# Latent attention begun inside the recurrence's last tile, with norms, weights and filler moved

### What does this kernel compute?

```python
u = x @ w_in[l]
(cb, cc, ch, cg, cq, ckv, kpe, mg, rcols, rg) = _split(u, IN_SIZES)
y_conv = _short_conv_branch(cb, cc, ch, cg, conv_w[l])       # 512 wide, 3 taps
y_mla = _mla_branch(cq, ckv, kpe, mg, ...)                   # latent attention, 8 heads
y_rwkv = _rwkv7_branch(rcols, rg, ...)                       # recurrence, 8 heads of 64
mix = jnp.concatenate([y_conv, y_mla, y_rwkv], axis=-1)
x = _layer_norm(DEEPNORM_ALPHA * x + mix @ w_out[l], ln_g[l], ln_b[l])

def _mla_branch(c_q, c_kv, k_pe, gate, q_norm_g, w_uq, kv_norm_g, w_ukv, cos, sin):
    q = (_rms_norm(c_q, q_norm_g) @ w_uq).reshape(B, S, MLA_HEADS, QK_HEAD)
    q_nope, q_pe = q[..., :QK_NOPE], q[..., QK_NOPE:]
    kv = (_rms_norm(c_kv, kv_norm_g) @ w_ukv).reshape(B, S, MLA_HEADS, QK_NOPE + V_DIM)
    k_nope, v = kv[..., :QK_NOPE], kv[..., QK_NOPE:]
    q = jnp.concatenate([q_nope, _rope(q_pe, cos, sin)], axis=-1)
    k_pe = _rope(k_pe[:, :, None, :], cos, sin)
    ...
    o = _causal_block_attention(q, k, v)
    return o.reshape(B, S, MLA_DIM) * jax.nn.silu(gate)
```

### What was edited?

- The items after the recurrence's last raw tile are now ckv 0-1, cq 0-3, kpe, then the last four conv items mixed with the mg items; before, the four conv items stood before cq. The recurrence's walk now ends at the last tile's second conv item (`conv, l, 3, 1`) rather than at ckv.
- ckv, cq and kpe are taken, squared and normed during the last recurrence tile, in tiles of the recurrence that are free by then. GpSimd sums the squares, so that one matmul by ones for each norm is left of four and two. The rotation of kpe moves beside a conv item.
- Weights of the value products and of each pair are fetched in two halves, each as soon as its part of `small_w` is free; the first are fetched in the last recurrence tile's second half.
- The value products are put between the steps of the last group norm, with weaves. The meeting between recurrence and attention is gone for TensorE, GpSimd and SyncE.
- For each pair the rotary queries are projected and rotated first, and 5, 8, 8, 0 weaves stand before the pair's scores.
- Weaves after the L, AK and RB batches of each half are dropped (66 half-grains a tile, not 72).
- Conv taps have a queue of their own in VectorE, ahead of the other aside work.

```diff
-CONV_AT = (0, 3, 7, 11, 16)
+CONV_AT = (0, 3, 7, 11, 12)
+def late_items(conv, gates):
+    rest = conv[CONV_AT[-1]:]
+    return [*rest[0:2], *gates[0:2], rest[2], *gates[2:4], rest[3], *gates[4:]]
...
+        for n in range(2):
+            add(("ckv", l, n), 4, ("shifted", l, RWT - 1))
         for n in range(4):
-            add(("cq", l, n), 4, ("shifted", l, RWT - 1))
-        for n in range(2):
-            add(("ckv", l, n), 4)
+            add(("cq", l, n), 4)
         add(("kpe", l), 4)
-        for h in range(MLA_H):
-            add(("mg", l, h), 4)
+        for name in late_items(conv, [("mg", l, h) for h in range(MLA_H)]):
+            add(name, 4)
...
-                    next(V.aside, None)
+                    if next(V.taps, "none") == "none":
+                        next(V.aside, None)
...
+                if what == "done" and x.name[0] in ("cq", "ckv") and x.name[2]:
+                    kind, l, n = x.name
+                    Q.wait_ge(SR.after("c_square", *x.name))
+                    Q.wait_ge(GR.last())
+                    Q.tt(rs[kind], rs[kind], c_sq, ADD).then_inc(*GR.step("c_squares", *x.name))
...
-            elif kind in ("cq", "ckv", "kpe"):
-                E.wait_ge(VR.after("mixed", name[1], RWT - 1))
-                E.wait_ge(E.conv_free)
-                o = kpe if kind == "kpe" else (cq if kind == "cq" else ckv)[name[2]]
-                E.act(o, b, ACT.Copy).then_inc(*SR.step("wide", *name))
+            elif kind in ("cq", "ckv"):
+                l, n = name[1:]
+                E.wait_ge(VR.after("mixed", l, RWT - 1))
+                E.wait_ge(PR.after("a", l, RWT - 1))
+                E.wait_ge(SR.after("decay", l, RWT - 1))
...
+                E.act(c_sq if n else rs[kind], b, ACT.Square).then_inc(*SR.step("c_square", *name))
+                E.act((cq if kind == "cq" else ckv)[n], b, ACT.Copy).then_inc(*SR.step("wide", *name))
...
-            batch(VR, ("L", *u), lambda i, c: (abd[:, i, :], bbd[:, i, :]))
+            batch(VR, ("L", *u), lambda i, c: (abd[:, i, :], bbd[:, i, :]), beside=0)
...
-            for _ in range(5):
-                weave(T, 3)
-                next(tail, None)
-            for j in range(CONV // P):
-                until(T, "conv", l, j, 3)
-            PR.note("all", "rwkv", l)
-            meet(T, "rwkv", l)
+            return tail
...
+                    if (j, half) == (RWT - 1, 1):
+                        for n in range(2):
+                            fetch_small(Y, l, 0, n, PR.after("RK", l, j, half))
...
+        def entry(U, l, tail, *more):
+            U.walk.open("mg", l, MLA_H - 1)
+            weave(U, 3)
+            next(tail)
+            for n in range(2):
+                for step in more:
+                    step(n)
+                weave(U, 2)
+                next(tail)
+            next(tail)
+            weave(U, 4)
+        PAIR_FIRST = (5, 8, 8, 0)
+        def latent_tensor(T, name, q, half):
+            if name[0] == "cq" and name[2] == 0 and (q, half) == (1, 0):
+                mean_square(T, "ckv", name[1], 1)
+            elif name[0] == "kpe" and (q, half) == (1, 0):
+                mean_square(T, "cq", name[1], 3)
+            elif name[0] == "conv" and name[2:] == (3, 0) and (q, half) == (1, 0):
+                rope_tensor(T, kpe, ("k_rope", name[1]), SR.after("wide", "kpe", name[1]))
+        def mean_square(T, kind, l, last):
+            b, freed = side.take(VR, "variance", kind, l)
+            T.wait_ge(freed)
+            T.wait_ge(GR.after("c_squares", kind, l, last))
+            T.mm(b, ones_all, rs[kind], True, True).then_inc(*PR.step("c_squares", kind, l))
...
+            entry(T, l, tail, values)
...
             for hp in range(MLA_H // 2):
...
+                project("q", 0, wq, cq, NARROW[0].after("narrow", l, 1 + hp), VR.after("c_normed", "cq", l))
+                project("q", 1, wq, cq)
+                rope_tensor(T, qp, ("q_rope", l, hp), SR.after("q", l, hp, 0))
+                project("q", 2, wq, cq, NARROW[1].after("narrow", l, 1 + hp))
                 for n in range(2):
...
+                    project("k", n, wk, ckv)
+                weave(T, PAIR_FIRST[hp])
```

More of the change, by code:

```diff
@@ L327, in build @@
         FIRST = Count(sem("first_tile_loaded"), 16)
-        LORAS, NARROW = Count(sem("lora_loaded"), 16), Count(sem("narrow_weights_arrived"), 16)
+        LORAS, NARROW = Count(sem("lora_loaded"), 16), [Count(sem(f"narrow_weights_arrived{n}"), 16) for n in range(2)]
         ARRIVED = [Count(sem(f"weights_arrived{n}"), 16) for n in range(RING)]
@@ L378, in build @@
         yT, y2 = mix[:, 8, :], mix[:, 9, :]
[L379 to L382, removed]
+        cq, ckv = [*(carried[:, S * n:S * n + S] for n in range(3)), t1], [low, diff]
+        rs = {"cq": rs_q, "ckv": cum}
+        c_sq, kpe, kpe_t, qp = t2, rw_prev, kk, rr
+        kn, qn = (rw_inv, kx), (rw_pos, vv)
+        small_w = blocks.rearrange("p a b -> p (a b)")
+        Vt = tokens.rearrange("p (a b) c -> p a (b c)", a=QT)
+        levels = level_all.rearrange("p a b -> p (a b)")
+        mE = reset.rearrange("p a b -> p (a b)"), levels[:, 0:S]
+        mstats = levels[:, S:S + 16].rearrange("p (a b) -> p a b", b=4)
+        mPT = states, cum.rearrange("p (a b) -> p a b", b=P)
         carried_ctx.close()
@@ L499, in tensor_weave @@
                             PR.note("wide", *part.name)
+                    latent_tensor(T, item.name, q, half)
                     if item.name[0] == "out" and item.name[2] == 1 and half and q == 0:
@@ L518, in scalar_weave @@
                     E.act(split_hi[x % SPLITS][:, :, :], source, ACT.Copy).then_inc(*HIGH.step("split", x))
+                elif what == "half":
+                    latent_scalar(E, x[0].name, x[1:])
                 elif what == "done":
@@ L528, in vector_weave @@
                     V.tt(lo[:, :, :], source, hi[:, :, :].bitcast(F32), SUB).then_inc(*LOW.step("split", x))
-                    next(V.aside, None)
+                    if next(V.taps, "none") == "none":
+                        next(V.aside, None)
+                elif what == "half":
+                    latent_vector(V, x[0].name, x[1:])
                 elif what == "done":
@@ L626, in vector_take @@
             if kind in ("rwgate", "mg") or (kind == "conv" and name[3] == 0):
+                if kind == "mg" and name[2] == 4:
+                    drain(V.aside)
                 m = name[2] + {"rwgate": 12, "mg": 4, "conv": 0}[kind]
@@ L642, in vector_take @@
                 V.tt(cu[:, 2:S + 2], cch, b, MUL).then_inc(*VR.step("wide", *name))
-                V.aside = chain(V.aside, conv_taps(V, l, j))
-            elif kind == "cq" and name[2] == 0:
-                drain(V)
+                V.taps = conv_taps(V, l, j)
             elif kind == "out":
@@ L705, in vector_take, with drain @@
                 V.tt(x_ring[m % 4], x_ring[m % 4], b, ADD).then_inc(*VR.step("wide", *name))
-        def drain(V):
-            for _ in V.aside:
+        def drain(work):
+            for _ in work:
                 pass
@@ L952, in rwkv_gpsimd @@
             GR.note("masks", l)
-            Q.walk.open("ckv", l, 1)
+            Q.walk.open("conv", l, 3, 1)
             until(Q, "low", l)
@@ L981, in rwkv_gpsimd @@
                     meet_before(Q, *u)
-                    weave(Q, 5)
+                    weave(Q, 2)
                     m3 = [P, HC, P]
@@ L1037, in rwkv_sync @@
             if l:
-                Y.wait_ge(PR.after("all", "rwkv", l - 1))
+                Y.wait_ge(PR.after("all", "unit", l - 1, RWT - 1, 1))
             Y.dma(lora[:, :], A["lora"][l]).then_inc(*LORAS.step("lora", l))
-            Y.walk.open("ckv", l, 1)
+            Y.walk.open("conv", l, 3, 1)
             until(Y, "low", l)
@@ L1057, in rwkv_sync @@
                 for half in range(2):
-                    weave(Y, 5 + 14 + 5)
+                    weave(Y, 2)
+                    if (j, half) == (RWT - 1, 1):
+                        for n in range(2):
+                            fetch_small(Y, l, 0, n, PR.after("RK", l, j, half))
+                    weave(Y, 14 + 5)
                     for c in range(HC * half, HC * half + HC):
@@ L1062, in rwkv_sync @@
                 tail = norm_others(Y, l, j)
[L1063 to L1067, removed]
+            return tail
         def rwkv_tensor(T, l):
-            T.walk.open("ckv", l, 1)
+            T.walk.open("conv", l, 3, 1)
             until(T, "low", l)
@@ L1116, in rwkv_products, with batch @@
             cs = range(half * HC, half * HC + HC)
-            def batch(reader, name, pairs, *after, width=P):
+            def batch(reader, name, pairs, *after, width=P, beside=1):
                 b, freed = side.take(reader, *name)
@@ L1128, in batch @@
                 m.then_inc(*PR.step(*name))
-                weave(T)
+                weave(T, beside)
             if half == 0:
@@ L1200, in rwkv_vector @@
             V.fill(cu[:, 0:2], 0.0).then_inc(*VR.step())
```

(117 more changed lines are left out.)

84 lines of the change are left out of this document (41 added, 43 removed).

### Where does the old version spend its time?

The page is one execution under the profiler, slowest core; times in us unless marked ns, Lnnn a source line. Parts: engine busy times, 40 slices in busy tenths (PEclk is TensorE's granted clock), DMA queues, the critical chain, the costliest instruction groups (busy, mean ns, idle before and its releaser), DMA issues.

```text
span 3988.8 us, 45009 instructions
## 1 busy us (share of the span) xinstructions
PE 3783.9 (95%) x18388; PEld 2995.7 (75%) x18388; DVE 1936.7 (49%) x3369; ACT 1370.9 (34%) x2510; POOL 342.5 (9%) x355
## 2 busy tenths in 40 slices
PE   8999998799998999998799998999999999999999
PEld 6878787466786878787656686777877777777887
DVE  5353544333555454535423567556944444444432
ACT  4232332233424332323233433333233444443322
POOL 2111102000121111111000131000000000000000
PEclk9999999899999999999999999999999999999999
DMA  3111111111122111111111122532333333234433
GB/s 144 53 64 53 53 54 55 40 53 53 66 93 77 64 53 63 54 53 53 43 53 53 53 95 94 153 120 106 122 106 95 131 114 110 82 120 145 142 132 116
DMA packets 88301, 337.48 MB, mean 85 GB/s; under 512 B 25504, under 2 KB 25888, under 8 KB 55200
## 3 DMA queue, kind: packets, MB, share of 16 engines
q1 hardware_dynamic: 88096, 334.61, 24.8%
HBM read 303.12 MB, written 31.46 MB: 84 GB/s over the span
## 4 chain that ended last, share of the span: by engine, by line
PE 84%; DVE 10%; ACT 3%; DMA 1%; issue 1%; SPq 0%; DVEq 0%; ACTq 0%
PE bank L151 83%; DVE weights_lo L159 2%; DVE mix L159 1%; PE bank L154 1%; ACT weights_hi L192 1%; DVE t L176 1%; DVE c_powers L159 1%; DVE mix L176 1%; ACT mix L192 0%; DVE abd L167 0%; DMA ld_bc<-in_bc 0%; ACT carried L192 0%; DVE diff L159 0%; ACT t L192 0%; DVE rs L176 0%
## 5 line engine op out<-in xcount | busy, mean ns | idle before, releaser
L151 PE MATMUL bank<-xhi,weights_hi 128*128 128x512 f32 x3072 | 1288.1, 419 | 63.1 <-DVE weights_lo L159 23.4
L159 DVE TENSOR_TENSOR weights_lo<-weights,weights_hi 128x512 fp32r<-128x512 f32 x976 | 689.4, 710 | 1076.8 <-ACT weights_hi L192 1072.5
L151 PE MATMUL bank<-xhi,weights_lo 128*128 128x512 f32 x3072 | 1207.9, 393 | 0.0
L151 PE MATMUL bank<-xlo,weights_hi 128*128 128x512 f32 x3072 | 1204.5, 392 | 0.0
L192 ACT ACTIVATE weights_hi<-weights 128x512 fp32r<-128x512 f32 x976 | 608.7, 627 | 1133.8 <-PE bank L151 1130.5
L151 PEld LDWEIGHTS bank<-xhi,weights_hi 128*128 128x128 f32 x3072 | 583.9, 190 | 200.7 <-issue 65.3
L151 PEld LDWEIGHTS bank<-xhi,weights_lo 128*128 128x128 f32 x3072 | 579.7, 189 | 128.4
L151 PEld LDWEIGHTS bank<-xlo,weights_hi 128*128 128x128 f32 x3072 | 583.4, 190 | 102.8 <-issue 8.5
L151 PEld LDWEIGHTS bank<-mix 128*128 128x128 f32 x1792 | 232.0, 191 | 35.6 <-ACT mix L192 18.1
L151 PE MATMUL bank<-mix 128*128 128x128 f32 x1792 | 237.0, 275 | 13.5 <-ACT mix L192 13.5
L151 PE MATMUL bank<-mix_hi,weights_hi 128*128 128x512 f32 x512 | 206.7, 404 | 8.3 <-DVE mix_lo L159 6.9
(11 more groups left out here) (386 smaller groups left out, 4213.4 us busy)
## 6 DMA issues: line engine op xcount, KB each, us to landing
weights<-in_wide SPq DMA_DIRECT2D x244, 1024.0 KB, 4.9
small_w<-in_narrow SPq DMA_DIRECT2D x10, 1024.0 KB, 4.9
spill<-cos SPq DMA_DIRECT2D x36, 256.0 KB, 2.0
spill<-sin SPq DMA_DIRECT2D x36, 256.0 KB, 2.0
head<-spill SPq DMA_DIRECT2D x32, 256.0 KB, 4.2
gate<-spill SPq DMA_DIRECT2D x32, 256.0 KB, 2.7
x_scratch<-mix SPq DMA_DIRECT2D x16, 256.0 KB, 5.8
ld_bc<-in_bc SPq DMA_DIRECT2D x16, 256.0 KB, 3.1
```

The costliest lines, as they stand in the source:

```text
L151: return Nothing() if self.e is None else self.e.matmul(o, lhsT, rhs, start=start, stop=stop)
L159: return Nothing() if self.e is None else self.e.tensor_tensor(o, a, b, op)
```

### How long did it take before?

| | before |
|---|---|
| time, median of 3 (lowest, highest) | 3990.69 us (3989.88, 3992.89) |
| the profiled execution's own time | 3990.85 us |
| span of the profile | 3988.8 us |
| TensorE busy | 3783.9 us (95%) |
| TensorE weight loads | 2995.7 us (75%) |
| VectorE busy | 1936.7 us (49%) |
| ScalarE busy | 1370.9 us (34%) |
| GpSimd busy | 342.5 us (9%) |
| mean granted TensorE clock | 0.983 |
| TensorE's share of the chain that ended last | 84% |

### What was predicted before the run?

The prediction took TensorE to bound the kernel, with elementwise engines mattering only where no projection work stands beside them. It summed 3991 - 90 + 16 to about 3916 us, range 3898 to 3940.

### Did it help?

The edit saved 1.3% of the run time.

| | before | after |
|---|---|---|
| time, median | 3991.45 us (4 executions) | 3940.96 us (4 executions, 3936.32 to 3944.62) |
| the profiled execution's own time | 3990.85 us | 3936.32 us |
| span of the profile | 3988.8 us | 3934.7 us |
| TensorE busy | 3783.9 us | 3770.2 us (96%) |
| VectorE, ScalarE, GpSimd busy | 1936.7, 1370.9, 342.5 us | 1938.1, 1377.6, 352.2 us |

The ratio is 0.9873, with a 95% interval from 0.9856 to 0.9890: faster by 50 us. The last line of the table places it: up to the first output projection 25.2 us came, and from there to the second 26.7 us ((2251.64 - 1029.85) - (2199.74 - 1004.68)), so 51.9 of the 54.1 us between the two profiled executions. In the 100-us windows of after, the first two lines answer to the two large windows of the earlier trace rows; the third and fourth are the windows that hold the attention's end in each layer.

A forecast was written before the change was run, and what follows sets the result against it.

The forecast's parts named there:

- What bounds the kernel: Whole kernel: TensorE runs out nearly everywhere; elementwise engines matter only where no projection work stands beside them.
- Idle and clock at the gap, 51 + 19 us: Last recurrence tile's end to first query pair, both layers: 51 us idle, 19 us slowness, most won back by filler.
- Rotary queries first, 13 us: Later query pairs in attention: waits for rotary queries vanish, about 13 us for two layers.
- Four full-precision matmuls a layer, 7 us: Latent norms: summing squares on GpSimd takes four full-precision matmuls from each layer, 7 us.
- the empty places in the third tile: Third recurrence tile: 66 places leave about six empty, at 0.84 us per uncovered batch waiting for ScalarE.
- what comes back, 16 us: Losses in the recurrence from empty places, square-root table loads and GpSimd's added sums: 8 us a layer, 16 us.
- table loads: Recurrence's serial chain: square roots now load tables of 1.28 us; counted within the 8 us a layer of losses.
- GpSimd's sums: GpSimd's queue: added sums of squares sit before its mask products; counted within the 8 us a layer, not priced separately.
- the 90 forecast: Whole kernel: all expected gains together, 90 us, before the 16 us of losses.
- The rival that was named: Last recurrence tile: tied in-order queues hold up both halves some 23 us apiece per layer, about 4010 us; slower 0.03.

### Why was the prediction near in kind and 25 us off in size?

**The main cause of the 50 us.** The kernel does the same matmuls but eight, and its time is set by how many of the places for filler (points in a chain where a weave may do one half-grain) are empty, and where. The change gives a recurrence tile 66 places for projection half-grains instead of 72. That part alone, put into the kernel before, took 3958.2 us against 3991.7: 33.6 of the 50 us. The rest of the change without that part took 3984.9 us, 6 us less than before. The two together give 50, more than 33.6 + 6; taken out of the change, the 66 places are worth 43.9 us. The value products, the early norms and the early rotary queries close the gap between recurrence and attention, but what they free counts only if half-grains are left for where it goes.

**What bounds the kernel.** That TensorE bounds it, with idle time where filler has run out, was right. After the change the old gap's two 100-us windows are 99.5 us busy at full clock, where they had been 75.9 us at 0.90 and 80.0 us at 0.91.

**Idle and clock at the gap, 51 + 19 us.** The prediction counted 51 us of idle and 19 us of lost clock in four windows, two a layer, and expected most of it back. It came: in the same four windows of after TensorE idles 0.9 us in all, at full clock. The reason was half wrong: I had filler beside the chains do it. Without any of the 11 half-grains between the group norm's steps, TensorE idles 0.87 us in 68 us there, and the whole kernel is faster than with them, 3917.8 us, since eight of the 11 then stand in the last head. The value products standing between the steps cover them. Doing the latent norms inside the recurrence is worth 9.7 us: put behind the last tile they made a single wait of 6.6 us and 3950.7 us in all.

**Rotary queries first, 13 us.** The prediction had the pairs' waits for rotary queries vanish. They did: the 9.1 us a layer are not in the trace after. What that is worth in time was not measured by itself. It needs no extra weaves before the middle pairs' scores; with 5, 4, 2, 0 instead of 5, 8, 8, 0 no such wait came back.

**Four full-precision matmuls a layer, 7 us.** Summing squares on GpSimd takes them from TensorE. The gain was not measured by itself; TensorE's busy time fell by 13.7 us in all, which holds the clock as well. The Trainium skill ("FP8 and Floating Point Precision", TensorE Precision Notes) says that true FP32 takes four passes through the array; the traces agree in so far as each such matmul is two records, 0.59 us long with starts 0.43 us apart, against starts every 0.23 us for the split kind.

**What wasn't counted as gain.** The prediction priced the 66 places only as a loss, the empty places in the third tile; alone they are the largest part of the gain. Part of it stood at the last tile's start. Before the last tile's first products, in each layer, VectorE emptied its queue of postponed work in one piece of 6.6 us, and TensorE waited 6.6 us. That wait is gone already when the kernel before gets 66 places and nothing else. It was visible in the trace of before, in a window that I left out since it lay ahead of the gap.

**The step that failed: what comes back, 16 us.** It was sized from six empty places at the third tile's end and from table loads, 8 us a layer. Of two larger terms one was missed and the other had no price. The six places were there, and TensorE's waits around them (505 to 560 us) came to 3.3 us in layer one.

- The attention's end. I counted places up to the last tile's end and not to the end of the attention. After the third tile 152 half-grains remain, and the places are 66 in the last tile, 11 in the entry, 21 before the pairs' scores and 64 in the heads, 162. Ten are empty: the first two of the last tile, where a gate still holds the latent items back, and all eight of the last head. That head is 24.7 us with 47 matmul records, at a mean clock of 0.58, with half speed for 23.9 us at a stretch, of which the last 3.4 us lie in the output projection. Ten weaves fewer before the middle pairs' scores filled it and gave 3919.9 us, so the empty head cost about 21 us.
- GpSimd's sums. They were named in the prediction but had no price of their own. Each waits in GpSimd's in-order queue for ScalarE's square, and the mask product that the recurrence needs next stands behind it: waits of up to 3.7 us and 6.8 us a layer, and the clock falls behind the longest (3.7 us, then starts every 0.43 us instead of 0.23). Leaving out the sums, and the waits for them with them, gave 3918.5 us, so they cost 22.5 us.

The two add to 44 us where 16 were set aside. 3941.0 - 21.0 - 22.5 is 3897.5 us as an estimate for both cured at once, which was not run; against 3991.5 that is 94 us of gross gain, near the 90 forecast. That the two simply add is an assumption.

**The rival that was named**, queues tied to each other holding up the last recurrence tile by 23 us in each half of each layer, had its mechanism right and its size not: GpSimd's queue made 6.8 us of waits a layer, and the sums cost 22.5 us in both layers together, not 92.

**What stays open.** I had expected 13 us from the 66 places alone and measured 33.6. Up to the second output projection the traces show 33.2 us of it: 24.7 us less idle time, the rest in shorter busy time. The wait of 6.6 us a layer told above went, 13.2 us in all; so did the waits for ScalarE of the last tile's bare products, 5.4 us in layer one. How much of the shorter busy time is clock isn't separated: TensorE was at half speed for 23.9 us in layer one before the output projection's start, against 34.1. Of the sums' 22.5 us the traces show 18.7 in the same stretch, 13.3 of them idle time. Of the last head's 21 us they show 12.6; the rest is a difference of medians only, and executions of one kernel lie up to 10 us apart here.

### What carries over to other kernels?

Where one stream of filler stands beside several serial chains, keep a ledger over the whole stream: half-grains released by each gate against places up to the next, and to the very end. A place too many costs an empty one later, at the end of the stream where the chain is barest; two numbers in a weave list were worth 21 us here. Before work is handed to an idle engine, look at what stands behind it in that engine's queue: 1.3-us sums on an engine busy for 9% of the span cost 22.5 us.

### What did the runs show of the hardware that had not been expected?

- A bare stretch costs more than its idle time, and no long wait is needed for the clock to fall. In the last head of the change TensorE's longest wait in the 20 us before the fall was 1.18 us. The clock fell at 984.2 us, after two waits of 1.18 and 0.96 us, and stayed at half speed for 23.9 us, through short products between waits of 0.7 to 2.8 us, until 3.4 us into the dense output projection:

```profile
982.60 0.33 PE L154 MATMUL bank<-ident,reset 128*128 128x128 f32 x1 [1.18 <-DVE reset L164]
983.89 0.56 PE L151 MATMUL bank<-states,tokens 128*128 128x128 f32 x2 [0.96 <-ACT states L192]
984.24 1.49 PE L151 MATMUL bank<-kx,vv 128*128 128x384 f32 x2
...
1007.80 0.52 PE L151 MATMUL bank<-mix_lo,weights_hi 128*128 128x512 f32 x1
1008.16 0.39 PE L151 MATMUL bank<-mix_hi,weights_lo 128*128 128x512 f32 x1
```

- With filler in that head the clock there was 0.98, and half speed came only for 6.8 us, from 0.9 us before the output projection's start, which waited 3.8 us.
- The same in the recurrence: without GpSimd's sums, and with them 6.8 us of waits in layer one's last tile, the output projection began 9.9 us earlier, and neither of the two stretches of 3.4 us at half speed in that tile was left.
